# Norm of the second FFN beside the mixer's out-projection, mixer weights requested earlier: a transformer layer on eight cores

## The chip, the cores and the metric

The kernel runs on one Trainium2 chip, on eight cores. Each core computes one of the eight samples of the batch by itself, with the same program, and the cores exchange nothing. The metric is the device time in microseconds of the slowest core. A profiled execution has its own time and, a little below it, its span from the first to the last instruction on the slowest core.

## The reference

One layer over 2048 latent tokens of width 1024 with a context of 256 tokens, for each sample:

1. FFN1: x and the context each get half a gated SwiGLU FFN (inner width 2816) of their modulated RMS norm. The modulation comes from the "ada" product of the conditioning vector with a 1024 x 9216 matrix.
2. The mixer: the normed x is projected to queries, keys, values, a Fourier branch and two gates. Attention of 8 query heads on 2 key heads reads latent and context keys; the Fourier branch is the real part of a two-dimensional DFT. Both branches are projected, gated and added, then go through the out-projection w_o and are added to x.
3. FFN2: again half a gated SwiGLU FFN of the modulated RMS norm of x.

```
x = x + 0.5 * g1 * _swiglu(_modulate(_rmsnorm(x, norm_ffn1[i]), sh1, sc1), ...)
mix = _merge(y_attn, _fourier_mix(f), ga, gf, w_attn_branch[i], w_fourier_branch[i], w_out[i])
x = x + g2 * mix
x = x + 0.5 * g3 * _swiglu(_modulate(_rmsnorm(x, norm_ffn2[i]), sh3, sc3), ...)
```

## The kernel before

**How the order is made.** A small class (Prog) records every instruction in the list of its engine, in the order in which the Python code runs. It keeps the last writer and the readers of each buffer, and puts the waits that follow from them ahead of the instruction. Each engine works through its own list in order. The method barrier makes every engine wait for all that was recorded so far on all engines, and for every DMA recorded so far.

**Data.** x stays transposed in SBUF for the whole run (xT, channels on partitions, tokens along the free dimension), in four blocks of 512 tokens; the context is a fifth block of 256. A large scratch area (arena) holds different things in each stage. Eight ring slots of 512 KB hold weight tiles. Weights are requested through WStream: request queues a tile, and the DMA is issued on POOL (L196) as soon as a slot is free, in the order of requests; done gives a slot back. In the FFNs four more slots in the arena are added. Tables for the DFT and the input x come through DMAs on SP.

**Loading x.** load_block_thunks makes a list of small functions for a block: eight half-tiles of 256 KB are loaded through six staging buffers (L299), transposed by TensorE in groups of four (L304) and copied to xT by ACT (L309) or DVE (L312). Block 0 is loaded ahead of the ada products (L370). The other blocks are loaded inside FFN1, each ahead of its norm, through the argument pre_block.

**The norm prologue.** mh_thunks makes 20 small functions for one block: squares on ACT (L418), eight statistics matmuls with ones on TensorE (L426, PSUM bank 6), one Ln (L430) and one Exp (L433) on ACT, and then eight pairs: a product on DVE (L438) and the scale and shift on POOL (L445), which writes the bf16 operand of the matmuls, hT. The product goes to two buffers in turn, so it waits for POOL's reading of the one before last. Inside the mixer, squares are on DVE (L421).

**The FFN.** The 2816 inner channels are taken in six groups of up to four times 128. In each group every block runs ffn_in (gate L574, up L580, SiLU on ACT L588, product on DVE L590) and then, one block later, ffn_out (L602, added to xT by DVE, L607). In the first group, block 0's prologue runs ahead of its ffn_in, and the prologues of the later blocks are put between the matmuls (the list side, popped a few thunks at a time).

**Between FFN1 and FFN2.** After FFN1 and a barrier comes a first pass over all blocks (keys, values, Fourier input). After another barrier the Fourier stage runs: 32 tables of 256 KB stream through the ring, each used in eight matmuls (L780, L781). Then, behind a barrier, comes the mixer: the requests of its weights in the order of use, the norm of block 0 and its q products (L846), and for each block attention (L863 to L920), the gated merge (L815, L939 to L947) and the out-projection: eight groups of eight matmuls (L964), each followed by one DVE instruction that adds to xT (L967), with two PSUM banks in turn. The norm of the next block runs inside the attention of the present one, except for FFN2: behind the last out-projection the first six FFN2 weight tiles are requested, then there is a barrier, and FFN2 begins with its block 0.

Of the kernel before, what the change touches and what calls it, by code (L numbers as in the profile page):

```python
# [17 lines left out]
NCH = 8  # L18
# [192 lines left out]
def build_program(stage=9):  # L211
# [19 lines left out]
    with ExitStack() as st:  # L231
        P = Prog(nc)
# [34 lines left out]
        W = WStream(P, ring_slots)  # L267
# [240 lines left out]
        def ffn_requests(wi_d, wo_d, gi):  # L508
            t0, nt = GROUPS[gi]
            return ([W.request(wi_d[t0 + i]) for i in range(nt)], [W.request(wi_d[11 + t0 + i]) for i in range(nt)],  # L510
                    [W.request(wo_d[t0 + i]) for i in range(nt)])

        def ffn(wi_d, wo_d, blocks, pre, with_ada=False, after_out=None, pre_block=None):
            hT_all = arena[:, 0:18432].rearrange("p (k n) -> p k n", n=2304)
# [20 lines left out]
            tiles[1] = ffn_requests(wi_d, wo_d, 1)  # L535
            hoff = 0
            for bi, b in enumerate(blocks):
                b["hoff"] = hoff
                b["hb"] = [Buf("hT%d_%d" % (bi, m)) for m in range(NCH)]
                hoff += b["ntok"]  # L540

            def mh_th(bi):
                b = blocks[bi]
                pre = pre_block(bi) if pre_block is not None else []
                return pre + mh_thunks(b["xsl"], b["xb"], b["ntok"], b["ia"], b["ish"],
                                       lambda m, hoff=b["hoff"], n=b["ntok"]: hT_all[:, m, hoff:hoff + n], b["hb"], 6)
            side = []
# [7 lines left out]
            for gi, (t0, nt) in enumerate(GROUPS):  # L555
# [56 lines left out]
                for bi, b in enumerate(blocks):  # L612
                    if gi == 0:
                        if bi == 0:
                            for th in mh_thunks(b["xsl"], b["xb"], b["ntok"], b["ia"], b["ish"],
                                                lambda m, n=b["ntok"]: hT_all[:, m, 0:n], b["hb"], 6):
                                th()
                        if bi + 1 < len(blocks):
                            side.extend(mh_th(bi + 1))
                            side_k[0] = (len(side) + 13) // 14 if bi > 0 else (len(side) + 6) // 7  # L620
                    ffn_in(b, bi % 2)
# [44 lines left out]
        UW_b = [[Buf("UW%d_%d" % (g, i)) for i in range(16)] for g in range(4)]  # L666
        yf_b = [[Buf("yf%d_%d" % (g, t)) for t in range(4)] for g in range(4)]

        if stage >= 3:
# [99 lines left out]
            P.barrier()  # L769
            tslots = [(ring[:, i // 2, (i % 2) * 1024:(i % 2 + 1) * 1024], Buf("tab%d" % i)) for i in range(16)]  # L770
            for mb in range(2):
                for ti in range(16):
                    idx = mb * 16 + ti
                    tap, tb = tslots[idx % 16]
# [21 lines left out]

            P.barrier()
            base = 17408
            hq = [arena[:, base:base + 4096].rearrange("p (k n) -> p k n", n=512),
# [18 lines left out]
            p2req = [dict(q=None, mid=[], o=[]) for _ in range(4)]  # L818
            p2req[0]["q"] = [W.request(win_d[i]) for i in range(4)]
            for t in range(4):  # L820
                r = p2req[t]
                if t + 1 < 4:
                    p2req[t + 1]["q"] = []
                for i in range(4):
                    if t + 1 < 4:
                        p2req[t + 1]["q"].append(W.request(win_d[i]))
                    r["mid"].append((W.request(wab_d[i]), W.request(win_d[8 + i]), W.request(wfb_d[i], 1024),
                                     W.request(win_d[12 + i])))
                r["o"] = [W.request(wo_d[i]) for i in range(4)]

# [121 lines left out]

            def outproj(t):
                r = p2req[t]
                b = lat_block(t)
                for m in range(NCH):
                    wo, wo_b = W.use(r["o"][m // 2])
                    wo3 = kv(wo, 256)
# [24 lines left out]
            for t in range(4):  # L983
# [11 lines left out]
                if nxt:  # L995
                    prev[0](); prev[1]()
                outproj(t)

# [27 lines left out]
        if stage >= 4:  # L1026
            pre = ffn_requests(w2i_d, w2o_d, 0)
            P.barrier()
            blocks = []
            for t in range(4):  # L1030
# [101 lines left out]
```

How the kernel before makes its waits and increments, by code:

```python
        def run(e, waits=waits, fn=fn, eng=eng):  # L92
            for k, v in waits:
                e.wait_ge(sems[k], v)
            ins = fn(e)
            ins.then_inc(sems[eng], 1)
# [17 lines left out]
        def run(e, waits=waits, fn=fn, key=buf.dsem):  # L114
            for k, v in waits:
                e.wait_ge(sems[k], v)
            for ins in fn(e):
                ins.then_inc(sems[key], 16)
# [10 lines left out]
        def run(e, waits=waits):  # L129
            for k, v in waits:
                e.wait_ge(sems[k], v)
```

## Time and profile before

| | |
|---|---|
| three runs, us | 2334.22, 2338.1, 2423.99 (median 2338.1) |
| profiled execution, us | 2340.87 |
| its span, slowest core (core 4), us | 2339.3 |
| spans of the eight cores, us | 2325.7 to 2339.3 |
| TensorE busy, share of the span | 2001.3 us, 86% |
| VectorE, ScalarE, GpSimd busy | 991.4, 772.6 and 321.3 us |
| TensorE's share of the chain that ended last | 71% |
| DMA | 138.50 MB written, 59 GB/s on average |

PE is TensorE's matmuls, PEld its weight loads, DVE is VectorE, ACT is ScalarE, POOL is GpSimd, SP is SyncE. A "q" behind an engine's name stands for its queue, which issues DMAs. L445 is line 445 of the kernel before. In a row of a timeline the first two numbers are start and length in us, and the bracket at its end gives how long the engine had been idle and what ended that. The chain of waits is followed back from the last instruction, at each step to what released it.

The stages by time: x and ada until 72.86, FFN1 to about 725, the first pass to 858.5, Fourier to 932.4, the mixer to 1748.8, FFN2 from 1767.7.

### The profile page before, as it was taken

Reading aid. Unit: us, or ns where it says so; the run is one execution under the profiler, and the core shown is the slowest. Engines: PE = TensorE matmul, PEld = TensorE weight load, DVE = VectorE, ACT = ScalarE, POOL = GpSimd, SP = SyncE. Lnnn points to the kernel's source line nnn. Section 1 sums busy time; section 2 is a strip of 40 time slices with the busy share of each in tenths; the row PEclk is TensorE's granted clock in tenths of the full one; section 3 lists DMA queues with packets and bytes.
Section 4 is the critical chain, followed back from the end, with each engine's and each line's share of the span. In section 5 each row is a group of like instructions: output and inputs, shape, how many; then the busy total and the mean of one; then the engine's idle time right before and its main releaser. Section 6 shows DMA issues by size and latency. Waiting matters only on the chain.

```text
span 2339.3 us, 29621 instructions; the slowest of 8 cores (2325.7 to 2339.3 us)
## 1 busy us (share of the span) xinstructions
PE 2001.3 (86%) x9395; PEld 882.6 (38%) x9570; DVE 991.4 (42%) x1356; ACT 772.6 (33%) x1294; POOL 321.3 (14%) x404
## 2 busy tenths in 40 slices
PE   2567999999996778689989989999886799999986
PEld 1233444444442333233433433343332244444433
DVE  0234443434444532554554464454432444344344
ACT  1223111011004420576667557657513211111111
POOL 1312000000003410410210220120013300000000
PEclk9789999999997988799999999999997899999998
DMA  9632221412122421601820650280092032021002
GB/s 181 127 88 41 55 54 37 90 38 54 37 55 41 77 95 50 104 1 18 145 37 1 112 87 1 46 148 1 9 152 47 0 54 53 3 54 28 1 36 108
DMA packets 46085, 138.50 MB, mean 59 GB/s; under 512 B 5104, under 2 KB 5360, under 8 KB 45808
## 3 DMA queue, kind: packets, MB, share of 16 engines
q0 software_dynamic: 31104, 109.07, 26.9%
q1 hardware_dynamic: 14832, 27.53, 3.7%
q8 instruction: 83, 1.36, 0.2%
q14 instruction: 66, 0.54, 0.1%
HBM read 237.24 MB, written 8.39 MB: 105 GB/s over the span
## 4 chain that ended last, share of the span: by engine, by line
PE 71%; DVE 10%; issue 7%; POOL 5%; DMA 4%; ACT 3%; DVEq 0%; ACTq 0%; SPq 0%; POOLq 0%
PE ps L574 14%; PE ps L580 13%; PE ps L602 9%; PE ps L815 8%; DVE xT L607 5%; PE ps L880 4%; PE ps L863 4%; POOL arena L445 4%; PE ps L881 4%; PE ps L964 3%; DMA tmpf<-x 2%; PE ps L846 2%; PE ps L426 2%; PE ps L738 1%; PE ps L781 1%
## 5 line engine op out<-in xcount | busy, mean ns | idle before, releaser
L588 ACT ACTIVATE tmpf<-ps 128x512 f32<-128x512 f32 (+1 forms) x198 | 113.0, 572 | 798.1 <-PE ps L574 796.5
L590 DVE TENSOR_TENSOR arena<-ps,tmpf 128x512 bf16<-128x512 f32 (+1 forms) x198 | 130.9, 661 | 526.4 <-PE ps L580 444.2
L607 DVE SCALAR_TENSOR_TENSOR xT<-ps,cols,xT 128x512 f32<-128x512 f32 x384 | 285.0, 749 | 85.4 <-PE ps L602 67.7
L574 PE MATMUL ps<-arena,ring 128*128 128x512 bf16 (+1 forms) x1232 | 289.0, 374 | 24.5 <-POOL arena L445 20.9
L602 PE MATMUL ps<-arena,ring 128*128 128x512 bf16 (+1 forms) x923 | 221.2, 375 | 58.7 <-DVE xT L607 43.9
L580 PE MATMUL ps<-arena,ring 128*128 128x512 bf16 (+1 forms) x998 | 226.6, 369 | 0.5
L870 ACT ACTIVATE arena<-ps 128x512 bf16<-128x512 f32 x320 | 185.3, 596 | 109.5 <-PE ps L863 92.1
L445 POOL TENSOR_SCALAR arena<-tmpf,cols 128x512 bf16<-128x512 f32 (+1 forms) x144 | 159.5, 1119 | 291.3 <-DVE tmpf L438 291.3
L574 PEld LDWEIGHTS ps<-arena,ring 128*128 128x128 bf16 x1264 | 124.9, 99 | 163.6 <-issue 30.4
L815 PE MATMUL ps<-arena,ring 128*128 128x512 bf16 x752 | 170.9, 381 | 6.5 <-DVE arena L920 5.7
L602 PE MATMUL ps<-arena 128*128 128x512 bf16 (+1 forms) x626 | 147.8, 371 | 17.5 <-DVE xT L607 7.5
L870 ACT ACTIVATE pt<-ps 128x512 bf16<-128x512 f32 x256 | 152.5, 597 | 29.8 <-DVE tmpf L889 15.0
L602 PEld LDWEIGHTS ps<-arena,ring 128*128 128x128 bf16 x944 | 79.5, 98 | 195.9 <-issue 140.9
L580 PEld LDWEIGHTS ps<-arena,ring 128*128 128x128 bf16 x1008 | 99.2, 98 | 108.8 <-issue 3.2
L880 PE MATMUL ps<-arena 128*128 128x512 bf16 x313 | 119.0, 380 | 24.4 <-ACT arena L870 21.2
L580 PE MATMUL ps<-arena 128*128 128x512 bf16 (+1 forms) x565 | 132.8, 377 | 0.7 <-issue 0.2
L918 DVE RECIPROCAL tmpf<-ps 128x512 f32<-128x512 f32 x32 | 107.4, 3357 | 60.2 <-PE ps L912 60.2
L438 DVE TENSOR_TENSOR tmpf<-xT,tmpf 128x512 f32<-128x512 f32 x128 | 87.3, 695 | 94.5 <-POOL arena L445 50.1
L891 DVE TENSOR_TENSOR tmpf<-tmpf,pt 128x512 f32<-128x512 f32 x96 | 68.5, 714 | 126.7 <-ACT pt L870 125.4
L881 PE MATMUL ps<-arena,cbf_sb 128*128 128x512 bf16 x315 | 120.4, 382 | 0.9 <-issue 0.7
L815 PEld LDWEIGHTS ps<-arena,ring 128*128 128x128 bf16 x768 | 75.4, 98 | 97.7 <-issue 8.7
L863 PE MATMUL ps<-arena 128*128 128x512 bf16 x284 | 104.3, 386 | 0.3
(116 smaller groups left out, 2196.4 us busy)
## 6 DMA issues: line engine op xcount, KB each, us to landing
ring<-w_in POOLq DMA_DIRECT2D x66, 512.0 KB, 7.3
ring<-w_ffn_in POOLq DMA_DIRECT2D x32, 512.0 KB, 7.1
ring<-w_ada POOLq DMA_DIRECT2D x29, 512.0 KB, 11.2
ring<-tabs SPq DMA_DIRECT2D x32, 256.0 KB, 5.2
ring<-w_ab POOLq DMA_DIRECT2D x16, 512.0 KB, 8.2
ring<-w_o POOLq DMA_DIRECT2D x16, 512.0 KB, 8.5
out<-tmpf SPq DMA_DIRECT2D x32, 256.0 KB, 2.0
ring<-w_ffn_out POOLq DMA_DIRECT2D x13, 512.0 KB, 7.9
```

The lines of the kernel that those rows point to most:

```text
L445: P.op(aff_eng, lambda e: e.tensor_scalar(out=hsl(m), in0=tmpf[:, tt, 0:ntok], scalar1=cols[:, ia, m:m + 1], scalar2=cols[:, ish, m:m + 1] ...
L574: ins = e.matmul(ps[pg][:, 0:n], wg3[:, k, co:co + 128], hT_all[:, k, hoff:hoff + n], start=(k == 0), stop=(k == 7))
L580: ins = e.matmul(ps[pu][:, 0:n], wu3[:, k, co:co + 128], hT_all[:, k, hoff:hoff + n], start=(k == 0), stop=(k == 7))
L588: P.op("act", lambda e, pg=pg, sg=sg: e.activation(out=tmpf[:, sg, 0:n], in_=ps[pg][:, 0:n], func=AF.Silu), reads=[ps_b[pg]], writes=[tmpf ...
L590: P.op("dve", lambda e, pu=pu, sg=sg, jj=jj: e.tensor_tensor(out=act[par][:, jj, 0:n], in0=ps[pu][:, 0:n], in1=tmpf[:, sg, 0:n], op=ALU.mult),
L602: ins = e.matmul(ps[po][:, 0:n], wo3[:, jj % 2, m * 128:(m + 1) * 128], act[par][:, jj, 0:n], start=(jj == 0), stop=(jj == cg - 1))
L607: P.op("dve", lambda e, m=m, po=po: e.scalar_tensor_tensor(out=b["xsl"](m), in0=ps[po][:, 0:n], scalar=cols[:, b["ig"], m:m + 1], in1=b["x ...
L815: ins = e.matmul(ps[pb][:, 0:512], w3[:, k, c0:c0 + 128], rhs(k), start=(k == 0), stop=(k == nk - 1))
L863: P.op("pe", lambda e: e.matmul(ps[pb][:, 0:512], kT[:, kvh, s * 128:(s + 1) * 128], Q[:, h, :], start=True, stop=True), reads=[kb, Q_b[h] ...
L870: P.op("act", lambda e: e.activation(out=PT[pi], in_=ps[pb][:, 0:512], func=AF.Exp, scale=ATTN_SCALE), reads=[ps_b[pb]], writes=[PT_b[pi]])
L880: e.matmul(ps[po][:, 0:512], Vt[:, s, kvh * 128:(kvh + 1) * 128], PT[pi], start=(s == 0), stop=(s == 17))
L881: return e.matmul(ps[pd][:, 0:512], ones_bf, PT[pi], start=(s == 0), stop=False)
```

## The change

Four edits, of which two are named:

- The requests of the mixer's weights move from behind the Fourier stage to ahead of it. The tables get half the ring (eight slots of 256 KB, before 16); the other four ring slots take the first four weight tiles. Behind the Fourier stage the four slots are given back, which issues the next four.
- In the last out-projection (t == 3) the thunks of the norm prologues of FFN2's blocks 0 and 1 are put between the groups of matmuls, five ahead of each of the eight. POOL first waits for TensorE's merge matmuls.
- The FFN skips the prologue of a block that is marked as built.
- In the FFN, block 0's prologue is made by mh_th(0), as for the other blocks, where it was a direct call of mh_thunks.

```diff
+        def ffn_prepare(blocks):
+            if "hoff" in blocks[0]:
+                return
...
+        def ffn_mh_thunks(blocks, bi):
+            b = blocks[bi]
+            return mh_thunks(b["xsl"], b["xb"], b["ntok"], b["ia"], b["ish"],
+                             lambda m, hoff=b["hoff"], n=b["ntok"]: hT_all_v[:, m, hoff:hoff + n], b["hb"], 6)
...
             def mh_th(bi):
-                b = blocks[bi]
+                if blocks[bi].get("built"):
+                    return []
                 pre = pre_block(bi) if pre_block is not None else []
-                return pre + mh_thunks(b["xsl"], b["xb"], b["ntok"], b["ia"], b["ish"],
-                                       lambda m, hoff=b["hoff"], n=b["ntok"]: hT_all[:, m, hoff:hoff + n], b["hb"], 6)
+                return pre + ffn_mh_thunks(blocks, bi)
...
                         if bi == 0:
-                            for th in mh_thunks(b["xsl"], b["xb"], b["ntok"], b["ia"], b["ish"],
-                                                lambda m, n=b["ntok"]: hT_all[:, m, 0:n], b["hb"], 6):
+                            for th in mh_th(0):
                                 th()
...
             P.barrier()
-            tslots = [(ring[:, i // 2, (i % 2) * 1024:(i % 2 + 1) * 1024], Buf("tab%d" % i)) for i in range(16)]
+            tslots = [(ring[:, i // 2, (i % 2) * 1024:(i % 2 + 1) * 1024], Buf("tab%d" % i)) for i in range(8)]
+            tab_ring = [sl for sl in W.free if any(sl is r for r in ring_slots[0:4])]
...
+            for sl in tab_ring:
+                W.free.remove(sl)
+            p2req = [dict(q=None, mid=[], o=[]) for _ in range(4)]
+            p2req[0]["q"] = [W.request(win_d[i]) for i in range(4)]
...
             P.barrier()
+            W.free.extend(tab_ring)
+            W._pump()
...
-            def outproj(t):
+            def outproj(t, early=()):
...
+                early = list(early)
+                ek = (len(early) + 7) // 8
                 for m in range(NCH):
+                    for _ in range(ek):
+                        if early:
+                            early.pop(0)()
                     wo, wo_b = W.use(r["o"][m // 2])
...
-                outproj(t)
+                early = []
+                if t == 3 and stage >= 4:
+                    ffn_prepare(ffn2_blocks)
+                    P.wait("pool", [("pe", P.cnt["pe"])])
+                    for bi in (0, 1):
+                        early += ffn_mh_thunks(ffn2_blocks, bi)
+                        ffn2_blocks[bi]["built"] = True
+                outproj(t, early)
...
             pre = ffn_requests(w2i_d, w2o_d, 0)
             P.barrier()
-            blocks = []
-            for t in range(4):
-                b = lat_block(t); b.update(ia=6, ish=7, ig=8); blocks.append(b)
-            ffn(w2i_d, w2o_d, blocks, pre, after_out=emit_output)
+            ffn(w2i_d, w2o_d, ffn2_blocks, pre, after_out=emit_output)
```

FFN1 is called with `pre_block=lambda bi: load_block_thunks(bi, (6, 6))`, before and after.

## Rows read from the trace of the kernel before

**Rows 1.** Timeline of all engines, start of the run.
```profile
20.22 1.09 PE L304 MATMUL ps<-ident_sb,tmpf 128*128 128x128 f32 x4 [20.22 <-DMA tmpf<-x]
...
49.52 1.09 PE L304 MATMUL ps<-ident_sb,tmpf 128*128 128x128 f32 x4 [3.61 <-DMA tmpf<-x]
50.79 0.69 DVE L312 COPY xT<-ps 128x512 f32<-128x512 f32 x1 [8.44 <-PE ps L304]
...
55.78 3.74 PE L426 MATMUL ps<-tbf,cbf_sb 128*128 128x512 bf16 x7 [0.24 <-issue]
...
72.86 2.72 PE L574 MATMUL ps<-arena 128*128 128x512 bf16 x6 [13.34 <-POOL arena L445]
```

**Rows 2.** Timeline of all engines, last out-projection and start of FFN2.
```profile
1734.13 13.76 PE L964 MATMUL ps<-arena,ring 128*128 128x512 bf16 x62 [2.65 <-DVE arena L947]
...
1741.53 0.53 POOL L196 DMA_DIRECT2D ring<-w_ffn_out  x1 [2.93 <-PE ps L964]
...
1749.34 4.26 ACT L418 ACTIVATE tbf<-xT 128x512 bf16<-128x512 f32 x8 [17.16 <-DVE xT L967]
...
1754.41 1.28 ACT L430 ACT_TABLE_LOAD   x1 [0.81 <-PE ps L426]
...
1757.22 1.29 DVE L438 TENSOR_TENSOR tmpf<-xT,tmpf 128x512 f32<-128x512 f32 x2 [8.47 <-ACT tmpf L433]
1758.09 9.44 POOL L445 TENSOR_SCALAR arena<-tmpf,cols 128x512 bf16<-128x512 f32 x8 [5.08 <-DVE tmpf L438]
...
1767.67 3.57 PE L574 MATMUL ps<-arena,ring 128*128 128x512 bf16 x8 [13.35 <-POOL arena L445]
...
1795.34 2.72 PE L574 MATMUL ps<-arena,ring 128*128 128x512 bf16 x6 [7.54 <-POOL arena L445]
```

**Rows 3.** Stages: window, length; busy (count) PE, PEld, DVE, ACT, POOL; clock; DMA.
```profile
1767.70:1813.20 45.50, 36.08 (x141) 15.07 (x145) 9.30 (x14) 18.64 (x28) 9.45 (x8) 0.83 0.03 6
```

**Rows 4.** Timeline of POOL and of PE, start of the mixer.
```profile
941.62 9.44 POOL L445 TENSOR_SCALAR arena<-tmpf,cols 128x512 bf16<-128x512 f32 x8 [3.49 <-DVE tmpf L438]
...
951.21 6.50 PE L846 MATMUL ps<-arena,ring 128*128 128x512 bf16 x16 [12.06 <-POOL arena L445]
```

**Rows 5.** Timeline of SP's queue: loads of x issued for block 1.
```profile
28.95 12.94 SPq L299 DMA_DIRECT2D arena<-x  x4
45.99 5.03 SPq L299 DMA_DIRECT2D tmpf<-x  x2
```

**Rows 6.** The tile x, the four loads issued from 28 to 42.
```profile
DMA to landing us min/median/max: 23.7/23.8/24.4
```

**Rows 7.** DMA queues from 28 to 51: packets, MB, share of 16 engines.
```profile
q0 software_dynamic: 798, 2.88, 76.6%
q1 hardware_dynamic: 797, 1.45, 26.4%
```

**Rows 8.** The tile x, the two loads issued from 76 to 79.
```profile
L299 SPq DMA_DIRECT2D arena<-x x2: 327/328/328, 77.0 to 78.5; - x2
...
  PE ps L304: 1.2, 1
...
DMA to landing us min/median/max: 9.8/10.8/11.9
```

**Rows 9.** The tile w_in, the four requests issued from 748 to 751.
```profile
DMA to landing us min/median/max: 6.4/9.3/12.2
```

**Rows 10.** Timeline of PE, start of the Fourier stage.
```profile
862.71 0.63 PE L781 MATMUL ps<-ring,arena 128*128 128x512 bf16 x1 [5.53 <-DMA ring<-tabs]
...
867.83 0.63 PE L781 MATMUL ps<-ring,arena 128*128 128x512 bf16 x1
```

**Rows 11.** The tile w_ffn_out, the two requests issued from 1749 to 1753.
```profile
DMA to landing us min/median/max: 15.9/16.8/17.8
```

**Rows 12.** Timelines of DVE and of ACT on core 0, end of the mixer.
```profile
1745.44 0.75 DVE L967 SCALAR_TENSOR_TENSOR xT<-ps,cols,xT 128x512 f32<-128x512 f32 x1 [0.98 <-PE ps L964]
...
1747.31 3.23 ACT L418 ACTIVATE tbf<-xT 128x512 bf16<-128x512 f32 x6 [17.69 <-DMA ring<-w_ffn_out]
```

More of the change, by code:

```diff
@@ L511, in ffn_requests @@
                     [W.request(wo_d[t0 + i]) for i in range(nt)])
+        hT_all_v = arena[:, 0:18432].rearrange("p (k n) -> p k n", n=2304)
+        def ffn_prepare(blocks):
+            if "hoff" in blocks[0]:
+                return
+            hoff = 0
+            for bi, b in enumerate(blocks):
+                b["hoff"] = hoff
+                b["hb"] = [Buf("hT%d_%d" % (bi, m)) for m in range(NCH)]
+                hoff += b["ntok"]
+        def ffn_mh_thunks(blocks, bi):
+            b = blocks[bi]
+            return mh_thunks(b["xsl"], b["xb"], b["ntok"], b["ia"], b["ish"],
+                             lambda m, hoff=b["hoff"], n=b["ntok"]: hT_all_v[:, m, hoff:hoff + n], b["hb"], 6)
         def ffn(wi_d, wo_d, blocks, pre, with_ada=False, after_out=None, pre_block=None):
@@ L535, in ffn @@
             tiles[1] = ffn_requests(wi_d, wo_d, 1)
[L536 to L540, printed above, removed]
+            ffn_prepare(blocks)
             def mh_th(bi):
-                b = blocks[bi]
+                if blocks[bi].get("built"):
+                    return []
                 pre = pre_block(bi) if pre_block is not None else []
-                return pre + mh_thunks(b["xsl"], b["xb"], b["ntok"], b["ia"], b["ish"],
-                                       lambda m, hoff=b["hoff"], n=b["ntok"]: hT_all[:, m, hoff:hoff + n], b["hb"], 6)
+                return pre + ffn_mh_thunks(blocks, bi)
             side = []
@@ L619, in ffn @@
                             side.extend(mh_th(bi + 1))
-                            side_k[0] = (len(side) + 13) // 14 if bi > 0 else (len(side) + 6) // 7
+                            side_k[0] = max(1, (len(side) + 13) // 14 if bi > 0 else (len(side) + 6) // 7)
                     ffn_in(b, bi % 2)
@@ L667, in build_program @@
         yf_b = [[Buf("yf%d_%d" % (g, t)) for t in range(4)] for g in range(4)]
+        ffn2_blocks = []
+        for t in range(4):
+            b = lat_block(t); b.update(ia=6, ish=7, ig=8); ffn2_blocks.append(b)
         if stage >= 3:
@@ L769, in build_program @@
             P.barrier()
-            tslots = [(ring[:, i // 2, (i % 2) * 1024:(i % 2 + 1) * 1024], Buf("tab%d" % i)) for i in range(16)]
+            tslots = [(ring[:, i // 2, (i % 2) * 1024:(i % 2 + 1) * 1024], Buf("tab%d" % i)) for i in range(8)]
+            tab_ring = [sl for sl in W.free if any(sl is r for r in ring_slots[0:4])]
+            assert len(tab_ring) == 4 and len(W.free) == 8 and not W.pending
+            for sl in tab_ring:
+                W.free.remove(sl)
+            p2req = [dict(q=None, mid=[], o=[]) for _ in range(4)]
+            p2req[0]["q"] = [W.request(win_d[i]) for i in range(4)]
+            for t in range(4):
+                r = p2req[t]
+                if t + 1 < 4:
+                    p2req[t + 1]["q"] = []
+                for i in range(4):
+                    if t + 1 < 4:
+                        p2req[t + 1]["q"].append(W.request(win_d[i]))
+                    r["mid"].append((W.request(wab_d[i]), W.request(win_d[8 + i]), W.request(wfb_d[i], 1024),
+                                     W.request(win_d[12 + i])))
+                r["o"] = [W.request(wo_d[i]) for i in range(4)]
             for mb in range(2):
@@ L773, in build_program @@
                     idx = mb * 16 + ti
-                    tap, tb = tslots[idx % 16]
+                    tap, tb = tslots[idx % 8]
                     P.dma("sp", lambda e, tap=tap, idx=idx: [e.dma_start(out=tap, in_=tabs_d[idx])], tb)
@@ L816, in mm8 @@
                 return ins
-            p2req = [dict(q=None, mid=[], o=[]) for _ in range(4)]
-            p2req[0]["q"] = [W.request(win_d[i]) for i in range(4)]
-            for t in range(4):
[L821 to L829, printed above, removed]
             def mh_steps(t):
@@ L1028, in build_program @@
             P.barrier()
-            blocks = []
-            for t in range(4):
-                b = lat_block(t); b.update(ia=6, ish=7, ig=8); blocks.append(b)
-            ffn(w2i_d, w2o_d, blocks, pre, after_out=emit_output)
+            ffn(w2i_d, w2o_d, ffn2_blocks, pre, after_out=emit_output)
         else:
```

## The prediction

> **What bounds the kernel now.** I read the page first: TensorE is busy for 86% of the span and holds 71% of the chain that ended last, so only time in which TensorE stands still, or gets more to do, can move the end. The table of stages and the chain of waits then showed where it stands still next to the edits, and I read each such place as a timeline, engine by engine.
>
> At the start TensorE waits for x: the eight transposes of block 0 run from 20.22 to 49.52, one per 4.2 us, each as its transfer lands; the first FFN1 matmul (L574) follows at 72.86 [rows 1]. Between mixer and FFN2 it waits 13.35 us for the norm prologue of block 0, whose last link is POOL (L445), and soon after 7.54 us for that of block 1 [rows 2]; the 45.5 us behind L574 hold 36.08 of matmuls [rows 3]. At the mixer's start it waits for POOL too, not for weights [rows 4].
>
> **The change part by part.**
>
> *A second load of block 0 of x.* FFN1's block 0 used to run the norm thunks alone; now it goes through mh_th(0), and FFN1 passes a pre_block that loads and transposes the block first. Block 0 is thus loaded twice, the second time between the ada tiles and its own norm, on the path. SP now issues these eight transfers where it issued block 1's: four from 28.95 and two from 45.99, the last at about 50.7 [rows 5]. They land 23.8 us after issue [rows 6], the sixth at 74.5. The seventh and eighth need staging that the second load's first two transposes free, at about 57 and 59, and queue behind the sixth. The rows show why a transfer takes so long: the weights' queue and x's had as many packets, 798 and 797 [rows 7], and x landed once per 4.2 us beside them. The DMA is still full of weights then: two transfers issued from 77.0, with no x ahead of them, took 9.8 and 11.9 us [rows 8]. So the seventh lands at 78.7, the eighth at 82.9. Transpose and eviction take 2.2 (0.2 to the start, then 49.52 to 51.48), the release 0.2, and from the first statistics matmul to L574 it was 17.1 (55.78 to 72.86) [rows 1]: L574 at 102.4, 29.5 late. Back comes the 1.2 us that block 1's last transpose waited for its transfer [rows 8], as the DMA is quiet by then. **+28.** Bounds: if the last two take only their own DMA time, 1.1 us each (5.5 transfers in 26.4% of 23 us [rows 7]), +22; at 5 us each, +30.
>
> *Mixer weights asked for before the Fourier stage.* Four w_in requests move from the mixer's start to the Fourier start; POOL has nothing else to do there. What they free: nothing. The first q matmul starts at 951.21, when the last L445 ends; the eight requests were out by 938.1, 3.49 us before the first L445, which waited for L438 [rows 4]; and a first w_in tile lands 6.4 us after its issue [rows 9], so by 944.5 at the latest. The Trainium skill, page "DMA: Bandwidth & Descriptors", section "Rules for kernel authors", says to issue a transfer early, compute, and wait for it late, since the fixed cost then overlaps. By that rule the sum would be some 6 us lower; by the rows nobody waited, so I take 0. What they cost: they run beside the table stream, which TensorE eats from 862.71 [rows 10]. Four w_in tiles alone took 13.8 us from first issue to last landing (12.2, and three issues of 0.53 ahead [rows 2, 9]). With equal packets four tables pass beside four tiles, at 1.1 us more each: until 858.5+13.8+4.4, 876.7. TensorE takes the first 13 matmuls at 0.43 us (862.71 to 867.83 is 12 of them [rows 10]) and the next at 0.22, eight per table, so it wants the fifth table at 872.4. **+4.** Bounds: 0 if the first tables are through before the weights start, 6 for weights that land as late as those of [rows 11]. Eight slots in place of 16 cost nothing by themselves: at 1.7 us a table they hold 14 us.
>
> *The prologue of blocks 0 and 1 beside the out-projection.* 40 thunks, five ahead of each of the eight m: 16 L445 on POOL, 16 squares and two Ln/Exp on ACT, 16 L438 on DVE, 16 statistics matmuls on TensorE. POOL's six requests for FFN2's first weights (the last at 1741.53 [rows 2]) now stand in program order behind the 16 L445. The barrier after them waits for every transfer asked for so far, those six too: on core 0 DVE's last L967 was through at 1746.2, and ACT resumed at 1747.31 only when w_ffn_out had landed [rows 12].
>
> The chain: m=0 starts on time at 1734.1. m=1 stands behind five statistics matmuls paced by squares (0.53 us each, 4.26 for 8) and ends at about 1739.6. One more statistics matmul, then table load, Ln and Exp (2.8, from 1754.41 to 1757.22): first L438 at 1742.9. The eight pairs run at L445's pace, 1.27. On DVE the L967 of m=3 stands behind the last pair, which ends at 1752.0; it takes 0.75 [rows 12] and frees the bank for m=5 at 1752.7. Behind m=5 stands block 1's last statistics matmul, 1754.5; then Ln and Exp without a table load, 1.6; block 1's first L438 at 1756.5, its last L445 done 10.3 later (1757.22 to 1767.53), at 1766.9 [rows 2]. Only now POOL issues the six. Six such tiles landed 20.4 us after the first issue (17.8, and five issues of 0.53 ahead [rows 2, 11]): 1787.3. The barrier opens 0.6 later, and I add 0.4 in case TensorE's clock falls in the gaps: L574 at 1788.3, not 1767.67, **+20.6**.
>
> What comes back: L574 to the first ffn_out of block 0 took 45.5 [rows 3]. Now there is no wait for block 1, no slow matmuls after it and no statistics of block 1: 136 matmuls at 0.216 are 29.4, and 2.6 for a slow start, 32 us: **-13.5**. Block 2's prologue stays where it was. Net **+7**. Bounds: +5 if the six land at the pace of [rows 9], +10 if the out-projection runs at the lower clock (3.57 for eight matmuls [rows 2], not 1.73).
>
> Sum: 28+4+7 = **+39** on the profiled execution's 2340.9 us (span 2339.3): 2380. The median shown is 2.8 lower: **2377**. By 2% of the median, 46.8 us, about what a measurement here can tell from no change, that still counts as none. The forecast's own range is 2366 to 2386.
>
> **The rivals.**
>
> A: the last x transfers land only when the weights have. The two issued from 77.0 landed at 86.8 and 90.4, though x's queue was empty [rows 8]. If the seventh and eighth likewise outlast a weight stream that is later by the x beside it (four transfers, 1.1 each), the eighth lands at 94, L574 starts at 113.5, and the sum is +50: 2388, slower by over 2%. It decides from a landing at 90.7, 7.8 after mine. For it: those two; against it: the equal packets and eight landings 4.2 us apart. 0.17.
>
> B: the overlap pays as meant. If the barrier did not hold for the six tiles, or they landed while the L445s run, L574 would start at about 1767, as now, and the 13.5 would stay: 28+4-14 = +18, 2356. Against it: [rows 12] and POOL's order. 0.07.
>
> C: the second load is hidden because its transfers are through when the ada tiles are: 4+7, 2349. Against it: [rows 5, 6]. 0.04.
>
> D: the prefetch pays, with the q matmuls starting when the weights are there and the tables unharmed: 28-6+7 = +29, 2367. The rule of the skill quoted above would have it so. Against it: [rows 4]. 0.03.
>
> **How the numbers follow.** The forecast has 0.69. The range from 2360 to 2390 leaves out B and C (0.11) and a part of A and of what I haven't seen. Slower by over 2% (above 2385): A, and 0.05 from the top of the forecast's own range, 0.22. Faster by over 2% would need -47, which no case gives: 0.02. Within 2%: 0.76.
>
> **What would show it.** In the changed kernel: sixteen half-tile loads of block 0 ahead of the first L574, and that L574 at about 102. A wait of TensorE for tables early in the Fourier stage, 2 to 5 us. The first six requests of FFN2's weights right behind POOL's sixteenth L445, TensorE idle for 25 to 30 us ahead of FFN2's first matmul, ended by a transfer, and then no wait for block 1. The mixer's first q matmul still released by L445. I am wrong if L574 starts before 92, if FFN2's first matmul comes less than 40 us after the out-projection's first, or if the shift changes by over 10 us anywhere else.

## The result: 2384.6 us, between no change and slower

The changed kernel takes 2384.58 us (median of 10 runs), the kernel before 2338.76 beside it; the ratio is 1.0199, 95% interval 1.0187 to 1.0211. The interval holds 2%, so by that bound the case is unclear. 2377 was forecast, with a range of 2360 to 2390, and 0.76 for a change within 2%, which the measurement does not decide. Two of the ten runs of the changed kernel and four of the ten before are slower executions, by 4 to 12%, which the ratio and its interval leave out.

The profiled execution took 2378.43 us, and its slowest core spans 2376.9. That is only 37.6 above the span before, since core 4 stood 8.7 above the mean of its eight cores in the execution before and core 7 now stands 4.5 above. The means of the cores' spans, 2330.6 and 2372.4, differ by 41.8; the rest up to the 45.8 between the medians lies between executions. For each stage I therefore compare the mean of the eight cores of the profiled executions, from the first matmul of one stage to the first of the next:

| stage (TensorE's first matmuls) | before | after | difference | forecast |
|---|---|---|---|---|
| start to FFN1 (L574, now L586) | 71.8 | 100.1 | +28.3 | +29.5, of which 1.2 comes back |
| FFN1 up to the Fourier stage | 785.8 | 784.7 | -1.1 | the 1.2 |
| Fourier, first to last matmul | 62.7 | 69.7 | +7.0 | +4 |
| end of Fourier to the last out-projection | 807.1 | 806.6 | -0.5 | 0 |
| out-projection, first to last matmul | 13.5 | 24.2 | +10.7 | together |
| gap to FFN2's first matmul | 21.3 | 30.0 | +8.7 | +20.6 |
| FFN2's first matmul to its first ffn_out | 44.9 | 31.5 | -13.4 | -13.5 |
| rest | 523.5 | 525.6 | +2.1 | 0 |

Line numbers are each kernel's own. In the changed kernel L586 and L592 are the FFN's gate and up matmuls and L614 is its ffn_out; L812 is the Fourier stage, L867 the first q product, L990 the out-projection and L993 its addition to xT.

**The start.** TensorE's timeline on core 7, from the last transpose of the first load on (columns: start, duration, instruction, in brackets the idle time before it and what ended it):

```profile
48.02 1.09 PE L304 MATMUL ps<-ident_sb,tmpf 128*128 128x128 f32 x4 [2.54 <-DMA tmpf<-x]
53.89 1.09 PE L304 MATMUL ps<-ident_sb,arena 128*128 128x128 f32 x4
55.89 1.09 PE L304 MATMUL ps<-ident_sb,arena 128*128 128x128 f32 x4 [0.90 <-ACT xT L309]
60.58 1.09 PE L304 MATMUL ps<-ident_sb,arena 128*128 128x128 f32 x4 [3.61 <-DMA arena<-x]
...
76.77 1.09 PE L304 MATMUL ps<-ident_sb,arena 128*128 128x128 f32 x4 [3.29 <-DMA arena<-x]
80.29 1.09 PE L304 MATMUL ps<-ident_sb,arena 128*128 128x128 f32 x4 [2.43 <-DMA arena<-x]
82.39 3.91 PE L426 MATMUL ps<-tbf,cbf_sb 128*128 128x512 bf16 x8 [1.01 <-DVE xT L312]
99.63 3.28 PE L586 MATMUL ps<-arena 128*128 128x512 bf16 x8 [13.34 <-POOL arena L445]
```

Eight more transposes than in [rows 1], six of them ended by a transfer of x, and then the norm prologue as before: 17.2 us from the first statistics matmul to L586, and the same wait of 13.34 for POOL. SP's queue issues the second load where it used to issue block 1's [rows 5], and the last two (the first two of the row at 55.06) behind the transposes that free their staging:

```profile
29.40 12.72 SPq L299 DMA_DIRECT2D arena<-x  x4
45.56 3.96 SPq L299 DMA_DIRECT2D tmpf<-x  x2
55.06 10.57 SPq L299 DMA_DIRECT2D arena<-x  x4
```

**The Fourier stage.** TensorE's waits there on core 7, on its timeline (the first, of 5.15, is the start of the stage and was there before, 5.53 in [rows 10]), and below them what a w_in tile takes from issue to landing:

```profile
888.36 0.58 PE L812 MATMUL ps<-ring,arena 128*128 128x512 bf16 x1 [5.15 <-DMA ring<-tabs]
...
898.10 0.38 PE L812 MATMUL ps<-ring,arena 128*128 128x512 bf16 x1 [1.44 <-DMA ring<-tabs]
...
902.37 0.38 PE L812 MATMUL ps<-ring,arena 128*128 128x512 bf16 x1 [2.39 <-DMA ring<-tabs]
...
905.54 0.38 PE L812 MATMUL ps<-ring,arena 128*128 128x512 bf16 x1 [1.28 <-DMA ring<-tabs]
```

```profile
L196 POOL DMA_DIRECT2D ring<-w_in x4: 535/552/604, 885.1 to 886.7; - x4
...
DMA to landing us min/median/max: 8.5/13.8/18.5
```

Three new waits, 5.1 us together, for the fourth, fifth and sixth table (eight matmuls use one table). Four tiles issued within 1.6 us land 8.5 to 18.5 us later; in [rows 9], without tables beside them, it was 6.4 to 12.2. The third to the sixth table land with them, each 0.2 to 0.5 us behind one of the four tiles, and the tables after these land 0.5 to 0.9 us apart. The mixer gains nothing from them: its first q matmul is still ended by POOL's last L445, as in [rows 4].

```profile
971.77 9.44 POOL L445 TENSOR_SCALAR arena<-tmpf,cols 128x512 bf16<-128x512 f32 x8 [5.66 <-DVE tmpf L438]
...
981.36 6.15 PE L867 MATMUL ps<-arena,ring 128*128 128x512 bf16 x16 [12.07 <-POOL arena L445]
```

**From the out-projection to FFN2.** All engines on core 7, where [rows 2] stood before:

```profile
1763.27 1.89 PE L990 MATMUL ps<-arena,ring 128*128 128x512 bf16 x8 [0.17 <-DVE arena L968]
...
1771.97 1.29 DVE L438 TENSOR_TENSOR tmpf<-xT,tmpf 128x512 f32<-128x512 f32 x2 [2.25 <-ACT tmpf L433]
...
1775.50 3.31 PE L990 MATMUL ps<-arena,ring 128*128 128x512 bf16 x8 [2.08 <-DVE xT L993]
...
1781.85 1.89 PE L990 MATMUL ps<-arena,ring 128*128 128x512 bf16 x8 [1.04 <-DVE xT L993]
...
1785.69 1.29 DVE L438 TENSOR_TENSOR tmpf<-xT,tmpf 128x512 f32<-128x512 f32 x2 [1.09 <-ACT tmpf L433]
1786.55 9.45 POOL L445 TENSOR_SCALAR arena<-tmpf,cols 128x512 bf16<-128x512 f32 x8 [4.28 <-DVE tmpf L438]
...
1795.95 2.18 POOL L196 DMA_DIRECT2D ring<-w_ffn_in  x4
1798.09 1.09 POOL L196 DMA_DIRECT2D ring<-w_ffn_out  x2
1817.31 3.57 PE L586 MATMUL ps<-arena,ring 128*128 128x512 bf16 x8 [29.91 <-DMA ring<-w_ffn_out]
...
1849.36 1.89 PE L614 MATMUL ps<-arena,ring 128*128 128x512 bf16 x8
```

From the first matmul of the out-projection, block 0's first L438 comes at 8.7 us, block 1's at 22.4, POOL is through with the sixteenth L445 at 32.7, the six requests follow it, and FFN2 starts at 54.0, ended by w_ffn_out: TensorE stands 29.91 us with both prologues long done. The window behind it is full, where [rows 3] had 36.08 busy in 45.50 (columns: window, length, then busy time and count of PE, PEld, DVE, ACT, POOL; clock, DMA share, GB/s):

```profile
1817.30:1849.30 32.00, 31.99 (x136) 13.94 (x137) 4.15 (x6) 12.17 (x19) 3.18 (x6) 0.91 0.55 99
```

### The profile page after: what moved, and what is told of

Read it like the earlier page. It is cut to its first block, busy times and chain, and to the rows that moved or that the text cites. A ratio compares the mean times of both kernels' runs of the same rounds, so it can differ in the third digit from the quotient of the medians.

```text
span 2376.9 us, 29915 instructions; the slowest of 8 cores (2361.9 to 2376.9 us)
## 1 busy us (share of the span) xinstructions
PE 2023.2 (85%) x9602; PEld 887.0 (37%) x9602; DVE 994.7 (42%) x1360; ACT 773.8 (33%) x1296; POOL 320.0 (13%) x404
## 4 chain that ended last, share of the span: by engine, by line
PE 70%; DVE 10%; issue 6%; DMA 6%; POOL 4%; ACT 3%; DVEq 0%; SPq 0%; ACTq 0%; POOLq 0%
PE ps L586 14%; PE ps L592 13%; PE ps L614 9%; PE ps L849 8%; DVE xT L619 5%; PE ps L901 4%; PE ps L884 4%; PE ps L902 4%; POOL arena L445 4%; DMA tmpf<-x 2%; PE ps L990 2%; PE ps L867 2%; PE ps L753 1%; PE ps L426 1%; DVE tmpf L939 1%
## 5 line engine op out<-in xcount | busy, mean ns | idle before, releaser
L586 PE MATMUL ps<-arena,ring 128*128 128x512 bf16 (+1 forms) x1264 | 291.8, 374 | 29.9 <-DMA ring<-w_ffn_out 29.9
L614 PE MATMUL ps<-arena,ring 128*128 128x512 bf16 (+1 forms) x944 | 225.4, 376 | 56.1 <-DVE xT L619 42.7
L592 PE MATMUL ps<-arena,ring 128*128 128x512 bf16 (+1 forms) x1008 | 228.0, 369 | 0.0
L445 POOL TENSOR_SCALAR arena<-tmpf,cols 128x512 bf16<-128x512 f32 (+1 forms) x144 | 158.1, 1109 | 334.7 <-DVE tmpf L438 334.7
L586 PEld LDWEIGHTS ps<-arena,ring 128*128 128x128 bf16 x1264 | 124.7, 99 | 169.9 <-issue 35.4
L614 PE MATMUL ps<-arena 128*128 128x512 bf16 (+1 forms) x640 | 150.3, 372 | 15.9 <-DVE xT L619 6.6
L614 PEld LDWEIGHTS ps<-arena,ring 128*128 128x128 bf16 x944 | 79.7, 98 | 196.3 <-issue 141.9
L592 PEld LDWEIGHTS ps<-arena,ring 128*128 128x128 bf16 x1008 | 99.3, 98 | 109.3 <-issue 4.1
L592 PE MATMUL ps<-arena 128*128 128x512 bf16 (+1 forms) x576 | 134.1, 377 | 0.0
L438 DVE TENSOR_TENSOR tmpf<-xT,tmpf 128x512 f32<-128x512 f32 x128 | 87.4, 697 | 89.9 <-POOL arena L445 49.5
```

The costliest lines, as they stand in the source:

```text
L445: P.op(aff_eng, lambda e: e.tensor_scalar(out=hsl(m), in0=tmpf[:, tt, 0:ntok], scalar1=cols[:, ia, m:m + 1], scalar2=cols[:, ish, m:m + 1] ...
L586: ins = e.matmul(ps[pg][:, 0:n], wg3[:, k, co:co + 128], hT_all[:, k, hoff:hoff + n], start=(k == 0), stop=(k == 7))
L592: ins = e.matmul(ps[pu][:, 0:n], wu3[:, k, co:co + 128], hT_all[:, k, hoff:hoff + n], start=(k == 0), stop=(k == 7))
L614: ins = e.matmul(ps[po][:, 0:n], wo3[:, jj % 2, m * 128:(m + 1) * 128], act[par][:, jj, 0:n], start=(jj == 0), stop=(jj == cg - 1))
```

## The experiments

Ten kernels, each timed against the kernel before on the same chip. Mean of the eight cores of each profiled execution, us, with the stages of the table above (to FFN1; Fourier; mixer proper, from its first q matmul to its last merge; out-projection; gap; to ffn_out), and the ratio to before with its interval:

| run | FFN1 | Four. | mixer | out-p. | gap | ffn_out | ratio |
|---|---|---|---|---|---|---|---|
| before | 71.8 | 62.7 | 779.9 | 13.5 | 21.3 | 44.9 | 1 |
| after | 100.1 | 69.7 | 779.7 | 24.2 | 30.0 | 31.5 | 1.0199 (1.0187 to 1.0211) |
| e1 | 70.8 | 72.5 | 780.2 | 23.8 | 30.9 | 31.5 | 1.0069 (1.0051 to 1.0087) |
| e2 | 100.5 | 70.1 | 781.1 | 24.0 | 9.8 | 31.9 | 1.0114 (1.0098 to 1.0130) |
| e3 | 101.0 | 62.7 | 778.7 | 23.8 | 30.5 | 31.5 | 1.0164 (1.0142 to 1.0186) |
| e4 | 70.9 | 62.5 | 780.7 | 25.4 | 9.9 | 31.1 | 0.9955 (0.9940 to 0.9970) |
| e5 | 100.3 | 62.7 | 779.6 | 23.8 | 30.2 | 31.5 | 1.0146 (1.0128 to 1.0165) |
| e6 | 100.6 | 71.7 | 780.6 | 24.0 | 16.3 | 35.6 | 1.0157 (1.0141 to 1.0173) |
| e7 | 70.8 | 62.8 | 789.1 | 13.6 | 9.0 | 31.4 | 0.9929 (0.9908 to 0.9951) |
| e8 | 100.8 | 62.7 | 779.2 | 13.5 | 21.8 | 45.0 | 1.0130 (1.0111 to 1.0148) |
| e9 | 71.3 | 62.7 | 788.7 | 13.6 | 1.9 | 29.3 | 0.9894 (0.9870 to 0.9918) |
| e10 | 100.1 | 64.3 | 781.2 | 23.8 | 29.9 | 31.6 | 1.0180 (1.0160 to 1.0200) |

The first three undo one part each, the fourth all three.

**e1, block 0 loaded once.** In mh_th of the changed kernel:

```diff
-                pre = pre_block(bi) if pre_block is not None else []
+                pre = pre_block(bi) if pre_block is not None and bi > 0 else []
```

> The changed kernel with block 0 of x loaded once (pre_block skipped for block 0). My theory: the second load stands on the path, so FFN1's first matmul returns from 100 to about 72 us, and nothing later moves: 27 us less than the changed kernel, about 2357. Rival: FFN1 gives the delay back anyway, because it has waits for x and weights of its own further on that shrink when it starts late; then FFN1's first matmul is early again but its first ffn_out is not, and the time falls by 10 us at most.

2355.40: 29.2 less than the changed kernel's 2384.58, and FFN1 starts at 70.8.

**e2, FFN2's requests ahead of the prologue's thunks.** Nothing else moves; the requests stand in POOL's order before the wait and the sixteen L445:

```diff
                 if t == 3 and stage >= 4:
                     ffn_prepare(ffn2_blocks)
+                    ffn2_pre = ffn_requests(w2i_d, w2o_d, 0)
                     P.wait("pool", [("pe", P.cnt["pe"])])
...
-            pre = ffn_requests(w2i_d, w2o_d, 0)
             P.barrier()
```

> The changed kernel with the six FFN2 weight requests recorded ahead of the early prologue, so that POOL issues four of them before its first L445. My theory: the late start of FFN2 is those six tiles behind sixteen L445 and a barrier that waits for them. FFN2's first matmul then follows the out-projection's first by about 34 us (last L445 done at 32.7, and 0.6 to 1.0 for the barrier), not 54: 20 us less, about 2364. Rival: the held-up out-projection itself (statistics matmuls ahead of its groups, L967 behind the pairs on DVE) or POOL's L445 is what FFN2 waits for; then at most 5 us less.

2364.94, 19.6 less. POOL issues five of the tiles ahead of its first L445 and the last at 1789.43, behind the eighth (slowest core, core 5), and FFN2's first matmul there is ended by the norm prologue of block 1 and no longer by a transfer:

```profile
1789.43 0.58 POOL L196 DMA_DIRECT2D ring<-w_ffn_out  x1
1804.08 3.57 PE L586 MATMUL ps<-arena,ring 128*128 128x512 bf16 x8 [9.46 <-POOL arena L445]
```

**e3, the Fourier stage as before.** Sixteen table slots, the requests for the mixer's weights behind the stage:

```diff
-            tslots = [(ring[:, i // 2, (i % 2) * 1024:(i % 2 + 1) * 1024], Buf("tab%d" % i)) for i in range(8)]
-            tab_ring = [sl for sl in W.free if any(sl is r for r in ring_slots[0:4])]
...
-            p2req[0]["q"] = [W.request(win_d[i]) for i in range(4)]
...
+            tslots = [(ring[:, i // 2, (i % 2) * 1024:(i % 2 + 1) * 1024], Buf("tab%d" % i)) for i in range(16)]
             for mb in range(2):
...
+            p2req[0]["q"] = [W.request(win_d[i]) for i in range(4)]
```

> The changed kernel with the Fourier stage as before: 16 table slots, mixer weights requested behind it. My theory: the early requests free nothing and slow the tables, so the Fourier stage goes from 69.4 back to 62.1 us (median of the cores), the mixer's first q matmul still follows the Fourier stage's last by 24 us, and the time falls by 7, to about 2377. Rival: the early request is worth what it was meant for; then the mixer starts up to 6 us later behind the Fourier stage and the time stays within 2 us of the changed kernel.

2375.97, 8.6 less; the Fourier stage is back at 62.7 and the step to the mixer no longer, 24.4 against 24.1.

**e4, the overlap alone:** e1, e2 and e3 together.

> All three together: one load of block 0, requests ahead of the early prologue, Fourier stage as before. What is left of the change is the prologue of FFN2's blocks 0 and 1 beside the out-projection. My theory: the three costs add up, 27+20+7 = 54 less than the changed kernel: about 2329, with FFN2's first matmul 34 us behind the out-projection's first (35 before) and its first ffn_out 31.5 later (45 before); against the kernel before 10 to 15 us less, about 2326. Rival: the overlap itself costs, since it holds TensorE in the out-projection; then no better than 2338.

2328.09, faster than before by 0.3 to 0.6%. The three single effects, 29.2, 19.6 and 8.6, come to 57.4; together they give 56.5. So the three costs add, and the part that is left, the prologue beside the out-projection with its tiles asked for first, pays 10 us.

**e5, eight slots and late requests.** Of e3, only the move of the requests; the tables keep their eight slots.

> The changed kernel with the mixer weights requested behind the Fourier stage again, but with the eight table slots kept. My theory: the tables are slowed by the weights that share the DMA with them, not by half the slots; Fourier stage 62 to 63 us, time as with 16 slots, about 2376. Rival: eight slots hold the stream back; Fourier stage 66 us or more, about 2380 or above.

2372.67, and the Fourier stage takes 62.7: half the slots cost nothing, the weights beside the tables all of it. Nor can the slots be what delays the three late tables of the changed kernel: these are among the first eight, which need no slot back. The time was expected at 2376 and comes out 3 lower, with no stage that shows why.

**e6, the six requests behind the barrier.**

```diff
-            pre = ffn_requests(w2i_d, w2o_d, 0)
             P.barrier()
+            pre = ffn_requests(w2i_d, w2o_d, 0)
```

> The changed kernel with the six FFN2 requests recorded behind the last barrier, not ahead of it; POOL issues them at nearly the same moment, behind its sixteenth L445. My theory: the barrier waits for all six though the first matmuls need only one, then a third tile; without that the first matmul comes 7 to 8 us behind the first request, not 21, TensorE then waits for tiles 3 and 4, and the time falls by 8 to 10 us: about 2375. Rival: FFN2 needs the six tiles anyway before it can go on, or the requests are simply late; then less than 3 us.

2374.86, 9.7 less, though each tile is asked for later than in the changed kernel. The barrier holds TensorE for transfers that its first matmul doesn't need; without it, TensorE waits for the first and the third of the six only (L592 is the up matmul; waits of TensorE from 1795 to 1850 on core 2: total, times, longest):

```profile
PE ps L586 <- DMA ring<-w_ffn_in: 17.0, 1, 17.0
PE ps L592 <- DMA ring<-w_ffn_in: 3.2, 1, 3.2
```

The second wait is most of why the step to ffn_out takes 35.6 and not 31.5. So taking the six tiles out of the barrier gains about half of what asking for them early gains (e2, 19.6 us). These are not two shares that add: in e2 the tiles are still in the barrier, which costs nothing there, since they have landed when POOL's last L445 is done.

**e7, the prologue in the mixer, not in the out-projection.** On the kernel before: statistics of both blocks during the last attention, with the squares on DVE and a bank and buffers of their own, fifteen of the sixteen pairs (L438 and L445) between the steps of the last merge, two behind each, then FFN2's requests and the last pair.

```diff
+                if t == 3 and stage >= 4:
...
+                    th0 = ffn_mh_thunks(ffn2_blocks, 0, 7, sq_eng="dve")
+                    th1 = ffn_mh_thunks(ffn2_blocks, 1, 7, sq_eng="dve", li=2, ri=0)
+                    side = th0[:12] + th1[:12]
+                    pairs = th0[12:] + th1[12:]
...
+                attention(t, side)
+                if pairs:
+                    P.wait("pool", [("pe", P.cnt["pe"])])
...
                     merge_step(t, m)
+                    for _ in range(2):
+                        if len(pairs) > 1:
+                            pairs.pop(0)()
...
+                if pairs:
+                    ffn2_pre = ffn_requests(w2i_d, w2o_d, 0)
+                    P.wait("pool", [("pe", P.cnt["pe"])])
+                    pairs.pop(0)()
                 outproj(t)
```

> One load, Fourier stage as before, and both blocks' prologues earlier still: statistics, Ln and Exp of blocks 0 and 1 inside the last attention, the sixteen pairs between the last merge's steps (one pair behind them), the FFN2 requests ahead of the out-projection. My theory: POOL's L445 then hides beside the merge, the out-projection is not held up, and FFN2's first matmul follows the out-projection's first by 15 to 16 us (before 35), its first ffn_out 30 later (before 45); the sixteen statistics matmuls cost 3 to 4 us in the attention: about 30 less than the kernel before, 2308. Rival: attention and merge have no room for this on DVE and ACT, and lose 10 us or more; then 2318 or above.

2323.62: faster than before (against e4 the intervals overlap), but 16 short of the theory and above the 2318 of the rival, by which attention and merge lose 10 us or more. The out-projection takes 13.6 again, as thought, and two things are missing. The gap is 9.0, since the tiles were asked for behind fifteen pairs, the last of them only when the out-projection had freed a slot of the ring (1749.20), and the barrier held for them again (core 2; L984 is the out-projection):

```profile
1741.59 13.97 PE L984 MATMUL ps<-arena,ring 128*128 128x512 bf16 x64 [2.43 <-DVE arena L962]
1742.22 1.07 POOL L445 TENSOR_SCALAR arena<-tmpf,cols 128x512 bf16<-128x512 f32 x1 [4.22 <-DVE tmpf L438]
1743.23 2.18 POOL L196 DMA_DIRECT2D ring<-w_ffn_in  x4
...
1749.20 0.53 POOL L196 DMA_DIRECT2D ring<-w_ffn_out  x1 [2.47 <-PE ps L984]
1764.58 3.57 PE L586 MATMUL ps<-arena,ring 128*128 128x512 bf16 x8 [9.02 <-DMA ring<-w_ffn_out]
```

And the mixer is 9.2 longer. The last merges keep their pace within 1 us; it is in the last attention. Two windows on core 0, before and in e7, from the same point of that attention (594.6 and 594.8 us after the mixer's first q matmul) to the start of the last merges, columns as in the window above:

```profile
1544.00:1678.00 134.00, 122.20 (x520) 48.34 (x519) 67.65 (x70) 90.46 (x157) 7.21 (x11) 0.98 0.20 33
```

```profile
1546.00:1688.60 142.60, 126.26 (x531) 50.62 (x540) 78.40 (x87) 93.50 (x162) 7.19 (x11) 0.98 0.19 33
```

The window is 8.6 longer. 4.1 of it is more matmul (the statistics, which I had priced at 3.5). The other 4.5 is idle TensorE: the waits of L895 for ACT's L885 (L880 and L870 before) grow from 3.8 to 5.2 us, and there are new ones, of 1.3 and 0.9 above all:

```profile
PE ps L895 <- ACT arena L885: 5.2, 9, 1.5
...
PE ps L895 <- ACT pt L885: 1.3, 1, 1.3
PE ps L426 <- DVE tbf L421: 0.9, 1, 0.9
```

My theory had not priced that idle time at all. So the rival holds for the attention, and the theory for the out-projection.

**e8, the second load alone.** The kernel before, with block 0 sent through the function that loads it again:

```diff
-                            for th in mh_thunks(b["xsl"], b["xb"], b["ntok"], b["ia"], b["ish"],
-                                                lambda m, n=b["ntok"]: hT_all[:, m, 0:n], b["hb"], 6):
+                            for th in mh_th(0):
                                 th()
```

> The kernel before with one line changed: FFN1's block 0 goes through mh_th(0), so that it is loaded twice. My theory: that alone costs 27 to 28 us, about 2366. Rival: it costs so much only together with the other edits; then 10 us or less.

The ratio is 1.0130; 1.013 times before's 2338.61 is 2369.0, 3 us more than expected; FFN1 starts at 100.8. So the term has nothing to do with the other parts, and e1's 29.2 from one side and 30.4 (interval 26.0 to 34.6) from the other bracket it.

**e9, e7 with its requests parted.** The four w_ffn_in tiles before the last two pairs, the two w_ffn_out tiles behind the barrier:

```diff
                     merge_step(t, m)
+                    if pairs and m == NCH - 1:
+                        ffn2_in = ([W.request(w2i_d[i]) for i in range(2)], [W.request(w2i_d[11 + i]) for i in range(2)])
...
-                    ffn2_pre = ffn_requests(w2i_d, w2o_d, 0)
...
             P.barrier()
+            ffn2_pre = ffn2_in + ([W.request(w2o_d[i]) for i in range(2)],)
```

> The kernel of the seventh run, with FFN2's four w_ffn_in tiles asked for ahead of the last two pairs of the prologue and the two w_ffn_out tiles behind the barrier. Theory (the barrier was held by tiles asked for just ahead of it): the four requests leave POOL when the last merge's matmuls end, about 1740.5 on core 0, and land 13.8 us later, before the out-projection ends at 1756.7; so the gap from out-projection to FFN2 falls from 9.0 to 1 to 2 us, and the time from 2323.6 to about 2316; the w_ffn_out tiles, asked for at about 1758, land well before block 0's ffn_out some 31 us later, so that this segment stays at about 31. Rival (FFN2's late start there came from the norm prologue itself or from the clock, not from the tiles): gap and time stay at 9 and 2323.

2315.03, the fastest of all, 1.1% under the kernel before (0.8 to 1.3%) and 69.6 us under the changed one. On core 0 FFN2 now follows 1.54 us after the out-projection, and its first eight matmuls take 1.89 us, not 3.57:

```profile
1737.94 2.29 POOL L196 DMA_DIRECT2D ring<-w_ffn_in  x4
1741.58 13.97 PE L984 MATMUL ps<-arena,ring 128*128 128x512 bf16 x63 [2.43 <-DVE arena L962]
1742.22 1.81 POOL L445 TENSOR_SCALAR arena<-tmpf,cols 128x512 bf16<-128x512 f32 x2 [1.99 <-DVE tmpf L438]
1757.09 1.89 PE L586 MATMUL ps<-arena,ring 128*128 128x512 bf16 x8 [1.54 <-DVE xT L987]
1757.79 1.12 POOL L196 DMA_DIRECT2D ring<-w_ffn_out  x2 [13.76 <-issue]
```

The same prologue, barrier and tiles as e7, another order: the rival, by which the prologue or the clock delays FFN2, is out.

**e10, two w_in tiles early in place of four,** the other two behind the Fourier stage:

```diff
-            p2req[0]["q"] = [W.request(win_d[i]) for i in range(4)]
+            p2req[0]["q"] = [W.request(win_d[i]) for i in range(2)]
             for mb in range(2):
...
             W._pump()
+            p2req[0]["q"] += [W.request(win_d[i]) for i in range(2, 4)]
```

> The changed kernel with two of the four w_in tiles asked for ahead of the Fourier stage, the other two behind it. Theory (each weight tile on the DMA delays one table, to one per 4.1 us): the third and fourth table come with the two tiles as now, the fifth and later ones at 0.7 us each behind them, so TensorE waits once, 1.5 us, in place of 1.4 + 2.4 + 1.3, and the clock rises no later; the Fourier stage takes about 64 us in place of 69.4 and the time is about 2379. Rival (a cost of the requests or of the eight slots that the number of tiles does not set): 69, 2384. The step to the mixer's first matmul stays at 24 us by both, though two of its tiles come only then.

The stage takes 64.3, with one wait of 1.4 on the slowest core (core 6; the 6.0 is the stage's start), and the step to the mixer stays at 23.9:

```profile
PE ps L803 <- DMA ring<-tabs: 6.0, 1, 6.0
PE ps L802 <- DMA ring<-tabs: 1.4, 1, 1.4
```

The time, 2381.16, is 3.4 below the changed kernel's, or 4.4 by the two ratios, each taken on its own chip; 5.6 were expected and 5.4 are gone from the stage. The interval (1.0160 to 1.0200, 9 us) is wider than what lies between.

## Why the prediction was right, point by point

**The second load: right.** It was worked out at 29.5 us later to L574 and came at 28.3. The seventh and eighth transfers, the ones in dispute, were priced to be there at 78.7 and 82.9; core 7, whose first transpose is 0.5 us earlier than in [rows 1], transposes them at 76.77 and 80.29. The chain behind them took 17.2, as read. Rival A needed the eighth at 94 (94.8 by its own terms, 90.4 and 4.4), rival C no second load on the path at all; both are out by these rows and by e8. The 1.2 that was to come back can't be told from the scatter of the next stage, though on core 7 none of block 1's transposes waits for a transfer any more.

**The mixer's weights: mechanism right, size wrong.** Nothing was freed, as argued from [rows 4], and e3 shows it: with the requests late again the step to the mixer stays at 24.4. Rival D is out. The Trainium skill's rule that was weighed there (page "DMA: Bandwidth & Descriptors", section "Rules for kernel authors": issue early, wait late) did not pay in this place: no run here shows a mixer matmul that started earlier by it. At FFN2 the trace agrees with it: asked for ahead of the prologue, the tiles let FFN2 start earlier (e2, 19.6 us). The cost was +4 in the sum and is 7.0 (8.6 in time by e3). The step that failed is "four tables pass beside four tiles, at 1.1 us more each", which came to 18.2 us in all. From the first issue at 885.1 to the last landing, 886.7 and 18.5 more, it was 20.1. And one wait was counted, for the fifth table, where there are three, for the fourth, fifth and sixth, because they come no faster than one per tile: 5.1 us. The rest is matmuls. PE's busy time over the stage on core 7 is 60.69 us (884 to 960), where it was 59.12 (849 to 918, with one matmul of another stage), and the clock is why. Three windows from 4.4 us ahead of the stage's first matmul, and the first two of the same core before, from 4.3 us ahead (columns as above):

```profile
884.00:892.00 8.00, 3.64 (x9) 1.31 (x10) 0.01 (x1) 0.00 (x0) 2.20 (x4) 0.51 0.73 147
892.00:900.00 8.00, 6.54 (x24) 2.36 (x22) 0.00 (x0) 0.00 (x0) 0.00 (x0) 0.85 1.03 188
900.00:908.00 8.00, 4.35 (x20) 1.90 (x21) 0.00 (x0) 0.00 (x0) 0.00 (x0) 1.00 1.03 290
```

```profile
849.00:857.00 8.00, 3.84 (x11) 1.35 (x11) 0.91 (x2) 0.00 (x0) 0.00 (x0) 0.57 0.68 226
857.00:865.00 8.00, 8.00 (x39) 3.64 (x38) 0.00 (x0) 0.00 (x0) 0.00 (x0) 1.00 0.96 339
```

1.00 is the 2.4 GHz level and 0.5 the 1.2; in the second window the granted clock is 0.85 where it was 1.00. In the third TensorE is at full clock and busy for 4.35 of 8 us, while the DMA's busy share reads 1.03. I had the price of an x transfer beside weights, one per 4.2 us, in [rows 1], and did not use it for tables of the same size. e10, which goes by one table per tile, was foretold within 0.3 us on the stage.

The size also varies from kernel to kernel. With the same Fourier stage as the changed one, e1 takes 72.5 us, e2 70.1 and e6 71.7: the cost is 7.0 to 9.8, 8.3 as the mean of the four, near e3's 8.6, and outside the 0 to 6 that bounded it in the sum. In e1 TensorE waits 2.31, 2.27 and 1.63 us for the three tables (core 3), and there the granted clock falls once more, where the third window above reads 1.00 (the third and fourth window from 4.4 us ahead of e1's first matmul):

```profile
870.50:878.50 8.00, 4.10 (x14) 1.25 (x13) 0.00 (x0) 0.00 (x0) 0.00 (x0) 0.75 1.02 240
878.50:886.50 8.00, 8.00 (x32) 3.34 (x31) 0.00 (x0) 1.08 (x2) 0.00 (x0) 0.83 0.60 202
```

**The prologue beside the out-projection: right.** Every link of the chain is where it was put (core 7's measured times in brackets): block 0's first L438 at 8.8 us from the out-projection's first matmul (8.7), block 1's at 22.4 (22.4), POOL free at 32.8 (32.7), FFN2 21.4 us after the first request (21.4), at 54.2 (54.0). As the mean of the cores, out-projection and gap grew by 19.4 for 20.6. e2 and e6 show that both causes named, POOL's order and the barrier, are real: the time falls by 19.6 us when the requests stand first, and by 9.7 when the barrier doesn't wait for them. Rival B, that the overlap pays as meant, is out for the change as it stands. As a design the overlap does pay: e4, e7 and e9 are all faster than before.

**What came back: right.** 13.4 for 13.5, and on core 7 32.05 us from L586 to L614 for 32.

**The sum.** +39 was forecast on a profiled execution. By the cores' means it is +41.8: the Fourier term 3 short and 2.1 in the last stage, to which I gave nothing, against 1.2 less each in the second load and in the prologue's chain and 0.5 less in the mixer. So misses of both signs cancel in part. The 2.1 can't be told from scatter: e8, whose FFN2 is that of the kernel before, takes 527.3 us there, 3.8 more than the kernel before. The medians of the runs differ by 45.8, 4 more than the stages. Of these, 2.7 are that the profiled execution of the changed kernel is its fastest (mean of the cores 2372.4, where the eight runs behind the ratio have 2375.1); in which stage the other runs are longer no trace shows.

## What to carry to other kernels

A barrier that waits for every transfer turns a prefetch issued just ahead of it into a wait: ask for the first tiles long before it and for those needed later behind it, and place requests by the queue of the engine that issues them, not by the line where they make sense. The overlap cost 6 us here (19.4 less the 13.4 that came back) with the requests behind sixteen POOL operations. With the requests ahead of these it gained 10 (e4, 2328.09 against 2338.09 before, on its chip). In e9, where the prologue had moved to where TensorE had other work and the tiles were asked for in two parts, the gain was 25.3 (2315.03 against 2340.33 before, on its chip). Before a load is moved earlier, look at what ended the consumer's wait, and at who eats from the same DMA engines at that moment.

## What the runs showed of the hardware

Two queues ran in step on the DMA engines, though their transfers differ in size: beside four 512 KB weight tiles, the 256 KB tables of another queue came one per tile, 0.2 to 0.5 us behind it, and each tile together with its table took (18.5 + 886.7 - 885.1 - 8.5) / 3, some 3.9 us. FFN2's first eight matmuls took 3.57 us where TensorE had stood for 9.02, 9.46 or 29.91 us, and 1.89 us in e9, where it had stood for 1.54. So the longer gaps cost 1.7 us in these eight matmuls beside their own length; up to ffn_out it is 2.1 (31.4 in e7, 29.3 in e9).
